# A two-layer encoder trunk with 32 experts: ten places for expert weights, gate and up in one transfer

## The chip, the cores and the metric

One core of one Trainium2 chip runs the whole program in one launch. The metric is the device time of that launch in microseconds, from the first to the last instruction. Everything is float32 on the outside; a few inner products are split into two reduced parts. Expert weights come from HBM once a layer and are used once.

## The reference, cut to what matters

Two layers. Each layer mixes the tokens (three attentions, gates, one output projection), normalises, sends each of the 512 tokens to 2 of 32 experts, and normalises again.

```python
for l in range(2):
    m = hybrid_mixer(h, ...)
    h = layer_norm(alpha * h + m, ln1_g[l], ln1_b[l])
    f = grouped_moe(h, ...)              # router, then for each expert that has rows:
    #   hid = silu(xb @ w_gate[e]) * (xb @ w_up[e]);  y = hid @ w_down[e]
    h = layer_norm(alpha * h + f, ln2_g[l], ln2_b[l])
```

`w_gate[l, e]` and `w_up[l, e]` are 1024 x 512, `w_down[l, e]` is 512 x 1024: 2 MiB each, 6 MiB an expert, 192 MiB a layer.

## The kernel before, in words

The code is written engine by engine, each engine with its own program; semaphores order them. One loop over the two layers (`l`) is in every engine's program. A layer is the mixer, `output` and `route` (projection, first normalisation, router, the lists of rows), then the **expert stage**, then the second normalisation.

In the expert stage each expert has a block of 64 rows (a second block of an expert, if one overflows, comes in `overflow`, behind the stage). TensorE does for expert e: `gate_up` (L891, 32 matmuls, waits for the gate and the up weights), the transposes of the rows of expert e+1 (`turn_rows`), four transposes of the hidden rows (`turn_hidden`), and `down` (L906, 16 matmuls, waits for the down weights). ScalarE does the silu and half of the copies, VectorE the product and the other copies. GpSimd gathers the rows of e+2 out of `h_rows` in HBM (`gather_rows`) and scatters the results of e to `y_halves` (`scatter_rows`); its transfers have a queue of their own, q0, while SP's go through q1.

SP alone issues the weight loads, in the order of its program, and waits before each until the place is free. There are **eight places** of 16 KB a partition (`XRING`, `expert_slot`, L405): four in `ring`, two in `xslot` (over `hT_hi`, `hT_lo`), one at the start of `scr`, and `wslot` (over `w_hi`, `w_lo`). Gate, up and down of expert 0, then of expert 1 and so on go round these places; piece n + 8 goes out when piece n was used: a gate or an up when `gate_up` is done, a down when `down` is done. The first eight go out as places come free during the mixer's end: two when the last attention is done, two at the end of the gating, two when the output projection is done (all `ring` places hold its weights until then), two after the router. The stage is a loop of four turns of eight experts (`EPT`, `NTURN`).

The host lays each weight out so that a partition reads one run of 16 KB (`rows_together`).

`norm_params` on GpSimd loads the parameters of a normalisation (two transfers of 512 KB): those of the second one right after the rows were written to `h_rows`, before the gathers.

Of the kernel before, what the change touches and what calls it, by code (L numbers as in the profile page):

```python
# [26 lines left out]
P = 128  # L27
T = 512
NT = T // P
D = 1024  # L30
# [34 lines left out]
EPT = 8  # L65
# [3 lines left out]
XRING = RING + 4  # L69
PIECE = 4096  # L70
CROWS = 72
UNIT = PIECE // 4
# [71 lines left out]
def trunk(nc, book, ins, out):  # L144
    (x, positions, ln_in_g, ln_in_b, w_in, b_forget, diff_lam, diff_norm_g, w_br, w_o, ln1_g, ln1_b,
     w_router, b_router, w_gate, w_up, w_down, ln2_g, ln2_b,
# [5 lines left out]
    with ExitStack() as ctx:  # L152
# [77 lines left out]
        ln_g, ln_b = scr[:, 4096:5120], scr[:, 5120:6144]  # L230
        xin = [scr[0:C, 7424:8448], scr[0:C, 8448:9472]]
        ysb = [scr[:, 9472:9984], scr[:, 16640:17152]]
        got = [[scr[:, 6144 + (2 * t + k) * 1024:6144 + (2 * t + k + 1) * 1024] for k in range(2)] for t in range(NT)]
        xT = [scr[:, 10240 + n * KD * C:10240 + (n + 1) * KD * C].rearrange("p (k c) -> p k c", c=C) for n in range(2)]
        act_g = [scr[C:2 * C, 11264 + n * DE:11264 + (n + 1) * DE] for n in range(2)]
        hid = [scr[C:2 * C, 12288 + n * DE:12288 + (n + 1) * DE] for n in range(2)]
        hidT = [scr[:, 13312 + n * FE * C:13312 + (n + 1) * FE * C].rearrange("p (k c) -> p k c", c=C) for n in range(2)]
# [22 lines left out]
        row_hot = scr[:, 6144:6144 + 2 * NT * C].rearrange("p (k t c) -> p k t c", k=2, c=C)  # L260
        blk_val = scr[:, 6656:6656 + 2 * NT * NBLK].rearrange("p (k t b) -> p k t b", k=2, b=NBLK)
        empty, second, y_at, x_at = (scr[:, 7168 + NBLK * n:7168 + NBLK * (n + 1)] for n in range(4))
# [93 lines left out]
        slots += [xslot[:, 0, :], xslot[:, 1, :], scr[:, 0:PIECE], wslot[:, :]]  # L356
# [47 lines left out]

        def expert_slot(e, m):  # L405

            return (6, 7, 0, MRING, 1, 2, 4, 5)[(3 * e + m) % XRING]

# [16 lines left out]
        with nc.Block() as block:  # L425

            def over_load(sp, one, j, b):
# [4 lines left out]
                for s, w in enumerate((w_gate, w_up, w_down)):  # L432
                    src = w[one, bass.ds(e, 1)].rearrange("o q p c -> p (o q c)")
                    sp.dma_start(ring[:, s, :], src).then_inc(over_w.sem, over_w.tick(by=16))
# [36 lines left out]
            def _(sp):  # L471
# [15 lines left out]
                for src, dst in ((c_bf16, cb[:, :]),  # L487
                                 (w_router.rearrange("(k p) e -> p k e", p=P), wr.rearrange("p (k e) -> p k e", e=NEXP)),
                                 (b_router.partition_broadcast(P), br[:, :]),
                                 (ln_in_g.partition_broadcast(P), ln_g),  # L490
                                 (ln_in_b.partition_broadcast(P), ln_b)):
# [4 lines left out]
                with sp.Fori(0, DEPTH) as l:  # L496
# [44 lines left out]
                    def expert_piece(n, key, e):  # L541

                        s, m = expert_slot(n // 3, n % 3), n % 3
                        src = (w_gate, w_up, w_down)[m][one, e].rearrange("o q p c -> p (o q c)")
                        sp.dma_start(slots[s], src).then_inc(land[s].sem, land[s].tick(key, 16))

                    def used(n, i=NTURN - 1):

                        multiplied(("y", n // 3) if n % 3 == 2 else ("gu", n // 3), i)


                    for n in range(XRING):
                        if n == 0:
                            multiplied(("o", "s", NSTEP - 1))
                        elif n == 1:
                            multiplied(("g", "s", KD - 1))
                        elif expert_slot(n // 3, n % 3) < MRING:
                            released([p_ for p_ in pieces if in_slot[p_] == expert_slot(n // 3, n % 3)][-1])
                        elif expert_slot(n // 3, n % 3) == MRING:
                            sp.wait_ge(y_ready.sem, y_ready.at("y", l))  # L560
                            alone(sp)
                        else:
                            multiplied("router")
                        expert_piece(n, ("first", n), slice(n // 3, n // 3 + 1))
                    with sp.Fori(0, NTURN - 1) as i:
                        book.scope = "pair"
                        for n in range(3 * EPT):
                            used(n, i)
                            after = n + XRING
                            expert_piece(after % (3 * EPT), None, bass.ds(i * EPT + after // 3, 1))  # L570
                    book.scope = "tail"
                    for n in range(3 * EPT - XRING):
                        used(n)
                        after = n + XRING
                        e = (NTURN - 1) * EPT + after // 3
                        expert_piece(after, None, slice(e, e + 1))
# [3 lines left out]
                    for n in range(2):  # L580
                        sp.wait_ge(y_stored[n].sem, y_stored[n].at("y", l))
                        alone(sp)
# [21 lines left out]
            def _(pe):  # L604
# [286 lines left out]
                def gate_up(n, slots, b):  # L891

                    wg, wu = cols(slots[0]), cols(slots[1])
# [12 lines left out]
                def down(n, s, b):  # L906

                    w = cols(s, FE)
# [14 lines left out]
                def expert_turn(l, i):  # L923

                    def piece_landed(e, m):
                        s, n = expert_slot(e, m), 3 * e + m

                        pe.wait_ge(land[s].sem, land[s].at(("first", n % XRING), l) + i * land[s].total["pair"]
                                   + 16 * (n // XRING))
                        return s  # L930
# [1037 lines left out]
```

## Time and profile before

| what | value |
|---|---|
| time, median of 3 runs | 2485.87 us (2482.28 to 2487.8) |
| profiled execution, span | 2486.3 us |
| TensorE matmul busy | 2107.3 us, 85% |
| HBM read | 524.66 MB |
| expert stage of layer 1, first `gate_up` to the end of the last `down` | 723.65 to 1221.58 us |
| expert stage of layer 2, the same | 1946.57 to 2446.41 us |
| mean of the DMA rate in the span | 218 GB/s |

The span of the profiled execution is the time from its first to its last instruction, and there is nothing to add around it: it is within 0.5 us of the median. The page divides the span into 40 slices of 62 us; two stretches of eight slices with a DMA rate near 410 GB/s are the two expert stages. Names of places in the SP view come from the addresses; inside the loop the weight named in a row is that of the first turn.

### The profile page before, as it was taken

How to read it: one execution, taken by the hardware profiler on the slowest of the kernel's cores; microseconds unless marked ns; L12 is line 12 of the kernel's file. 1: busy time of each engine (PE TensorE's matmuls, PEld its weight loads, DVE VectorE, ACT ScalarE, POOL GpSimd, SP SyncE). 2: the span in 40 equal slices, each digit the busy share in tenths (PEclk: the TensorE clock that was granted, in tenths of full speed). 3: DMA queues.
4: the chain of work that ended last, by engine and by line, in shares of the span. 5: the costliest groups of instructions: out<-in, count | busy, mean ns of one | idle time of the engine just before them, and what ended most of it. 6: DMA issues, size and time to landing. Idle time of an engine off the chain costs nothing.

```text
span 2486.3 us, 29712 instructions
## 1 busy us (share of the span) xinstructions
PE 2107.3 (85%) x9820; PEld 1191.1 (48%) x9820; DVE 911.2 (37%) x1764; ACT 549.5 (22%) x1168; POOL 227.7 (9%) x369
## 2 busy tenths in 40 slices
PE   4999998999958888788579999999998698778882
PEld 3776775776433223222257767757744232222231
DVE  5765644544331111011268564544434211110114
ACT  2344244143010100000033422533421000000000
POOL 0000001000011111111100000100001111111112
PEclk9999998999979989899879999999999798998996
DMA  5211410413269999999632114114143699999993
GB/s 184 91 69 35 136 68 35 136 69 119 93 238 408 400 413 409 407 417 414 251 124 102 35 68 136 35 69 135 46 175 137 265 400 410 410 407 407 419 410 129
DMA packets 96860, 541.44 MB, mean 218 GB/s; under 512 B 19011, under 2 KB 21827, under 8 KB 72161
## 3 DMA queue, kind: packets, MB, share of 16 engines
q1 hardware_dynamic: 76576, 504.75, 51.3%
q0 software_dynamic: 12864, 25.20, 2.9%
q10 hardware_dynamic: 7296, 9.97, 1.6%
q8 instruction: 62, 1.02, 0.2%
q14 instruction: 62, 0.50, 0.1%
HBM read 524.66 MB, written 23.07 MB: 220 GB/s over the span
## 4 chain that ended last, share of the span: by engine, by line
PE 57%; DMA 20%; DVE 11%; issue 6%; ACT 3%; ACTq 1%; POOL 1%; DVEq 0%; SPq 0%; POOLq 0%
PE ps L895 11%; DMA xslot<-in_w_up 9%; PE ps L637 7%; PE ps L639 7%; PE ps L638 7%; PE ps L911 7%; PE ps L823 5%; PE ps L837 4%; DMA ring<-in_w_up 3%; DMA wslot<-in_w_up 3%; DMA scr<-in_w_up 3%; PE ps L739 2%; PE ps L790 2%; DMA scr<-scr 2%; PE ps L761 2%
## 5 line engine op out<-in xcount | busy, mean ns | idle before, releaser
L1736 DVE TENSOR_TENSOR scr<-scr,ps 64x512 f32<-64x512 f32 x64 | 44.2, 691 | 876.5 <-ACT scr L1215 876.5
L637 PE MATMUL ps<-hT_lo,w_hi 128*128 128x512 f32 (+1 forms) x832 | 339.1, 408 | 22.3 <-DVE w_lo L1273 14.3
L639 PE MATMUL ps<-hT_hi,w_hi 128*128 128x512 f32 (+1 forms) x832 | 327.0, 393 | 0.0
L638 PE MATMUL ps<-hT_hi,w_lo 128*128 128x512 f32 (+1 forms) x832 | 326.2, 392 | 0.0
L895 PE MATMUL ps<-ring,scr 128*64 128x512 f32 x512 | 240.8, 626 | 39.8 <-issue 21.2
L1019 ACT ACTIVATE scr<-ps 128x512 f32<-128x512 f32 (+3 forms) x334 | 151.9, 456 | 503.5 <-PE ps L911 400.0
L896 PE MATMUL ps<-ring,scr 128*64 128x512 f32 x512 | 238.5, 621 | 0.0
L1039 ACT ACTIVATE w_hi<-ring 128x1024 fp32r<-128x1024 f32 x124 | 130.6, 1053 | 392.1 <-PE ps L639 319.6
L1273 DVE TENSOR_TENSOR w_lo<-ring,w_hi 128x1024 fp32r<-128x1024 f32 x124 | 150.8, 1216 | 106.7 <-ACT w_hi L1039 99.5
L637 PEld LDWEIGHTS ps<-hT_lo,w_hi 128*128 128x128 f32 (+1 forms) x832 | 156.8, 188 | 63.7 <-issue 13.9
L823 PE MATMUL ps<-scr,ring 128*128 128x512 f32 x384 | 170.6, 606 | 3.3 <-ACT scr L1019 3.3
L639 PEld LDWEIGHTS ps<-hT_hi,w_hi 128*128 128x128 f32 (+1 forms) x832 | 156.4, 188 | 35.4
L638 PEld LDWEIGHTS ps<-hT_hi,w_lo 128*128 128x128 f32 (+1 forms) x832 | 157.1, 189 | 31.7 <-issue 1.0
L895 PEld LDWEIGHTS ps<-ring,scr 128*64 128x64 f32 x512 | 72.0, 144 | 195.8 <-issue 195.8
L1215 ACT ACTIVATE scr<-ps 64x512 f32<-64x512 f32 x64 | 37.6, 588 | 552.6 <-PE ps L896 552.6
L895 PE MATMUL ps<-xslot,scr 128*64 128x512 f32 x256 | 127.9, 658 | 35.8 <-DMA xslot<-in_w_up 25.3
L911 PE MATMUL ps<-ring,scr 128*64 128x512 f32 x512 | 138.6, 691 | 18.8 <-DVE scr L1742 18.8
L1121 ACT ACTIVATE scr<-ps,small 128x128 f32<-128x128 f32 (+1 forms) x192 | 99.5, 524 | 172.3 <-DVE small L1424 172.0
L1424 DVE TENSOR_REDUCE small<-ps 128x2 f32<-128x256 f32 (+1 forms) x96 | 78.7, 822 | 155.4 <-PE ps L750 95.0
L896 PE MATMUL ps<-xslot,scr 128*64 128x512 f32 x256 | 127.1, 654 | 0.0
L823 PEld LDWEIGHTS ps<-scr,ring 128*128 128x128 f32 x384 | 74.1, 195 | 96.4 <-issue 96.4
L837 PE MATMUL ps<-ring,scr 128*128 128x512 f32 x256 | 111.3, 593 | 3.4 <-DVE scr L1488 3.4
(223 smaller groups left out, 2848.8 us busy)
## 6 DMA issues: line engine op xcount, KB each, us to landing
ring<-in_w_down SPq DMA_DIRECT2D x32, 2048.0 KB, 28.5
ring<-in_w_gate SPq DMA_DIRECT2D x32, 2048.0 KB, 33.6
ring<-in_w_up SPq DMA_DIRECT2D x32, 2048.0 KB, 33.3
ring<-in_w_in SPq DMA_DIRECT2D x30, 2048.0 KB, 8.1
xslot<-in_w_gate SPq DMA_DIRECT2D x16, 2048.0 KB, 32.3
xslot<-in_w_up SPq DMA_DIRECT2D x16, 2048.0 KB, 31.7
xslot<-in_w_down SPq DMA_DIRECT2D x16, 2048.0 KB, 27.6
scr<-in_w_gate SPq DMA_DIRECT2D x8, 2048.0 KB, 30.6
```

What stands on the lines that cost most here:

```text
L637: mm(out, a[0], b[1], start=first, stop=False)
L638: mm(out, a[1], b[0], start=False, stop=False)
L639: return mm(out, a[0], b[0], start=False, stop=last)
L823: ins = mm(bank[c % 4].t, wb[:, k, c * P:(c + 1) * P], oT[:, k, :], start=(k == 0), stop=(k == KB - 1))
L837: ins = mm(bank[b].t, yT[:, k, tok(t)], w[:, k % KB, half * 512:(half + 1) * 512], start=(k == 0), stop=(k == KD - 1))
L895: mm(bank[b].t[0:C, :], xT[n][:, k, :], wg[:, k, :], start=(k == 0), stop=(k == KD - 1))
L896: ins = mm(bank[b].t[C:2 * C, :], xT[n][:, k, :], wu[:, k, :], start=(k == 0), stop=(k == KD - 1))
L911: ins = mm(bank[b].t[half * C:(half + 1) * C, :], hidT[n][:, f, :], w[:, f, half * 512:(half + 1) * 512], start=(f == 0), stop=(f == FE - 1))
L1019: nc.scalar.activation(dst, src, ACT.Copy, scale=scale).then_inc(bank[b].read, 1)
L1039: nc.scalar.activation(unit_part(w_hi, name, q), raw_unit(name, q), ACT.Copy).then_inc(hi_ready.sem, hi_ready.tick((name, q)))
L1121: nc.scalar.activation(pbuf[:, n % 2, j, 0:W], bank[b].t[:, 0:W], ACT.Exp, bias=neg_max[n % 2][:, j:j + 1], accum_out=psum_row[n % 2][:, j ...
L1273: V.tensor_tensor(unit_part(w_lo, name, q), raw_unit(name, q), unit_part(w_hi, name, q).bitcast(F32), ALU.subtract).then_inc(lo_ready.sem, ...
```

## The change

`w_gate` and `w_up` become one array `w_gate_up`, in which a partition holds its 16 KB of gate and, behind it, its 16 KB of up. One transfer of 4 MiB loads both. There are four double places for these pairs (two in `ring`, one in `xslot`, one at `scr[:, 0:8192]`), taken in turn by e modulo 4, and two single places for down (`wslot` and `scr[:, 8192:12288]`), by e modulo 2: ten times 16 KB instead of eight. Pair e + 4 goes out when `gate_up` of e is done, down e + 2 when `down` of e is done. The loop of four turns is unrolled to 32 experts (`EPT = NEXP`). Small tiles in `scr` move to make room, among them the parameters of the normalisations; as the second one's now share columns with a pair place, they are loaded by GpSimd after the store of expert 28 (`LN2_AFTER`). SP also waits for the last two gathers before it loads results over their tiles.

```diff
-EPT = 8
+EPT = NEXP
...
-XRING = RING + 4
+XRING = RING + 6
...
+LN2_AFTER = 28
...
+        pair_slots = [(6, scr[:, 0:2 * PIECE]), (0, ring[:, 0:2, :].rearrange("p s c -> p (s c)")),
+                      (2, ring[:, 2:4, :].rearrange("p s c -> p (s c)")),
+                      (4, xslot[:, :, :].rearrange("p s c -> p (s c)"))]
+        down_slots = [(7, wslot[:, :]), (9, scr[:, 2 * PIECE:3 * PIECE])]
+        NPAIR, NDOWN = len(pair_slots), len(down_slots)
         def expert_slot(e, m):
-            return (6, 7, 0, MRING, 1, 2, 4, 5)[(3 * e + m) % XRING]
+            return pair_slots[e % NPAIR] if m == 0 else down_slots[e % NDOWN]
...
+                    multiplied(("g", "s", KD - 1))
+                    expert_piece(0, 1)
+                    sp.wait_ge(y_ready.sem, y_ready.at("y", l))
+                    alone(sp)
+                    multiplied(("m", NT - 1, 1))
+                    expert_piece(0, 0)
+                    expert_piece(1, 0)
+                    expert_piece(1, 1)
+                    expert_piece(2, 0)
+                    multiplied("router")
+                    expert_piece(3, 0)
...
+                    for e in range(EPT):
+                        if e + NPAIR < EPT:
+                            multiplied(("gu", e))
+                            expert_piece(e + NPAIR, 0)
+                        if e + NDOWN < EPT:
+                            multiplied(("y", e))
+                            expert_piece(e + NDOWN, 1)
...
-                    norm_params("ln2", ln2_g, ln2_b, l)
...
                             store(e)
+                            if e == LN2_AFTER:
+                                norm_params("ln2", ln2_g, ln2_b, l)
```

SP's program before, from the second weight load to the seventh. `bank6_full` is the end of the last gating projection, `y_ready` the gated sum, `bank7_full` the end of the output projection, `bank4_full` the router's product:

```order
L545 DMA wslot<-in_w_up 128x4096 [waits bank6_full]
L502 REGISTER_ALU
L545 DMA ring<-in_w_down 128x4096 [waits bank3_full]
L560 ISA
L545 ISA [waits y_ready]
L545 DMA ring<-in_w_gate 128x4096
L502 REGISTER_ALU
L545 DMA ring<-in_w_up 128x4096 [waits bank7_full]
L545 DMA ring<-in_w_down 128x4096 [waits bank7_full]
L502 ISA
L545 ISA [waits bank4_full]
L545 DMA xslot<-in_w_gate 128x4096
```

The same place in the changed program, from the first weight load:

```order
L552 ISA [waits bank6_full]
L552 DMA wslot<-in_w_down 128x4096
L556 ISA
L509 ISA [waits y_ready]
L552 ISA [waits bank7_full]
L552 DMA scr<-in_w_gate_up 128x8192
L552 ISA
L552 DMA ring<-in_w_gate_up 128x8192
L552 ISA
L552 DMA scr<-in_w_down 128x4096
L552 ISA
L552 DMA ring<-in_w_gate_up 128x8192
```

Four pieces were out ahead of the wait for the output projection (`bank7_full`), now one is; seven pieces' worth go out together behind it, and the fourth pair follows after the router.

The end of the stage in SP's program before (`bank2_full` and `bank4_full` are filled by `gate_up` of even and odd experts, `bank6_full` and `bank7_full` by `down`):

```order
L545 ISA [waits bank4_full]
L545 DMA ring<-in_w_gate 128x4096
L502 REGISTER_ALU
L545 DMA ring<-in_w_up 128x4096 [waits bank7_full]
L502 REGISTER_ALU
L545 DMA ring<-in_w_down 128x4096 [waits bank2_full]
L545 ISA [waits bank2_full]
L545 DMA ring<-in_w_gate 128x4096
L502 REGISTER_ALU
L545 DMA xslot<-in_w_up 128x4096 [waits bank6_full]
L502 REGISTER_ALU
L545 DMA xslot<-in_w_down 128x4096 [waits bank4_full]
```

And in the changed program:

```order
L552 ISA [waits bank4_full]
L552 DMA xslot<-in_w_gate_up 128x8192
L509 REGISTER_ALU
L552 ISA [waits bank7_full]
L552 DMA scr<-in_w_down 128x4096
L509 REGISTER_ALU
L552 ISA [waits bank6_full]
L552 DMA wslot<-in_w_down 128x4096
L509 REGISTER_ALU
L552 ISA [waits bank7_full]
L552 DMA scr<-in_w_down 128x4096
```

Before, the last three loads are gate, up and down of expert 31; now the pair of expert 31 comes first, and the downs of experts 29, 30 and 31 follow it.

## Rows read from the trace of the kernel before

**Rows 1.** Page, part 2: busy tenths in 40 slices of the span

```profile
PE   4999998999958888788579999999998698778882
DMA  5211410413269999999632114114143699999993
GB/s 184 91 69 35 136 68 35 136 69 119 93 238 408 400 413 409 407 417 414 251 124 102 35 68 136 35 69 135 46 175 137 265 400 410 410 407 407 419 410 129
```

**Rows 2.** Windows: length, busy (instructions) by engine, PE clock, DMA share, GB/s

```profile
640.00:660.00 20.00, 20.00 (x54) 9.34 (x53) 9.73 (x15) 1.09 (x2) 3.13 (x3) 1.00 0.06 26
720.00:740.00 20.00, 15.95 (x72) 6.13 (x74) 2.50 (x4) 0.98 (x2) 2.82 (x5) 0.78 0.35 122
740.00:760.00 20.00, 18.51 (x87) 7.14 (x85) 1.72 (x3) 1.39 (x3) 3.58 (x6) 0.91 1.00 408
960.00:980.00 20.00, 17.05 (x86) 6.63 (x84) 3.52 (x6) 3.06 (x4) 1.17 (x2) 0.91 1.01 428
```

**Rows 3.** Timeline of SP: start, length, line, transfer; expert loads 4, 5, 8, 9

```profile
627.99 0.33 SPq L545 DMA_DIRECT2D ring<-in_w_gate  x1
685.95 0.33 SPq L545 DMA_DIRECT2D ring<-in_w_up  x1
...
698.85 0.33 SPq L545 DMA_DIRECT2D xslot<-in_w_up  x1
733.52 0.34 SPq L545 DMA_DIRECT2D scr<-in_w_down  x1
```

**Rows 4.** Chain that ended last: start, length, what; layer 1, then layer 2's end

```profile
718.29 3.00 DMA scr<-h_rows,scr
...
835.79 34.03 DMA xslot<-in_w_up
...
1145.59 32.50 DMA scr<-in_w_up
...
1217.91 3.67 PE ps L911 x16
...
2403.24 27.91 DMA xslot<-in_w_up
...
2441.04 5.37 PE ps L911 x16
```

**Rows 5.** Timeline of PE: first gate_up, down of 0 and 7, gate_up of 31

```profile
723.65 1.11 PE L895 MATMUL ps<-scr 128*64 128x512 f32 x1 [1.14 <-DVE scr L1725]
...
735.76 3.65 PE L911 MATMUL ps<-ring,scr 128*64 128x512 f32 x16 [0.52 <-DVE scr L1742]
...
831.99 3.65 PE L911 MATMUL ps<-xslot,scr 128*64 128x512 f32 x16 [0.62 <-DVE scr L1742]
...
1208.28 0.61 PE L895 MATMUL ps<-ring,scr 128*64 128x512 f32 x1 [0.25 <-DMA xslot<-in_w_up]
```

**Rows 6.** DMA view: packets; queue (packets, MB, share); issues (count, KB, us to landing)

```profile
DMA packets 96860, 541.44 MB, mean 218 GB/s; under 512 B 19011, under 2 KB 21827, under 8 KB 72161
...
q8 instruction: 62, 1.02, 0.2%
...
ring<-in_w_in SPq DMA_DIRECT2D x30, 2048.0 KB, 8.1
ring<-in_w_br SPq DMA_DIRECT2D x6, 2048.0 KB, 7.6
...
h_rows<-h POOLq DMA_DIRECT2D x8, 512.0 KB, 3.4
...
scr<-in_ln_b POOLq DMA_DIRECT2D x4, 512.0 KB, 13.6
...
scr<-h_rows,scr POOLq DMA_INDIRECT x68, 8.6
```

More of the change, by code:

```diff
@@ L259, in trunk @@
         wts, rank, quo, bas, slotf, r8a, r8b, wsum = k8
-        row_hot = scr[:, 6144:6144 + 2 * NT * C].rearrange("p (k t c) -> p k t c", k=2, c=C)
-        blk_val = scr[:, 6656:6656 + 2 * NT * NBLK].rearrange("p (k t b) -> p k t b", k=2, b=NBLK)
-        empty, second, y_at, x_at = (scr[:, 7168 + NBLK * n:7168 + NBLK * (n + 1)] for n in range(4))
+        row_hot = scr[:, 12800:12800 + 2 * NT * C].rearrange("p (k t c) -> p k t c", k=2, c=C)
+        blk_val = scr[:, 13312:13312 + 2 * NT * NBLK].rearrange("p (k t b) -> p k t b", k=2, b=NBLK)
+        empty, second, y_at, x_at = (scr[:, 13696 + NBLK * n:13696 + NBLK * (n + 1)] for n in range(4))
         x_idx = scr[0:C, 16384:16384 + NBLK].bitcast(U32)
@@ L552, in _ @@
[L552 to L570, printed above, removed]
-                    book.scope = "tail"
[L572 to L576, printed above, removed]
+                    def expert_piece(e, m):
+                        (s, dst), w = expert_slot(e, m), (w_gate_up, w_down)[m]
+                        src = w[one, slice(e, e + 1)].rearrange("o q p c -> p (o q c)")
+                        sp.dma_start(dst, src).then_inc(land[s].sem, land[s].tick(("piece", e, m), 16))
@@ L889, in turn_rows, with gate_up @@
                     return ins
-                def gate_up(n, slots, b):
-                    wg, wu = cols(slots[0]), cols(slots[1])
+                def gate_up(n, both, b):
+                    wg, wu = (both[:, m * PIECE:(m + 1) * PIECE].rearrange("p (k c) -> p k c", k=KD) for m in range(2))
                     for k in range(KD):
@@ L904, in turn_hidden, with down @@
                     return ins
-                def down(n, s, b):
-                    w = cols(s, FE)
+                def down(n, piece, b):
+                    w = piece.rearrange("p (k c) -> p k c", k=FE)
                     for f in range(FE):
@@ L925, in piece_landed @@
                     def piece_landed(e, m):
[L926 to L930, printed above, removed]
+                        s, dst = expert_slot(e, m)
+                        pe.wait_ge(land[s].sem, land[s].at(("piece", e, m), l))
+                        return dst
                     for e in range(EPT):
@@ L935, in expert_turn @@
                         free(n, l, i)
-                        slots = [piece_landed(e, m) for m in range(2)]
+                        gate_and_up = piece_landed(e, 0)
                         free(2 + 2 * n, l, i)
-                        filled(gate_up(n, slots, 2 + 2 * n), 2 + 2 * n, ("gu", e))
+                        filled(gate_up(n, gate_and_up, 2 + 2 * n), 2 + 2 * n, ("gu", e))
                         expert_rows(e + 1, xin_land[(e + 1) % 2].start(l, i) + 16 * ((e + 1) // 2), l, i)
@@ L1786, in norm_params @@
                 def norm_params(key, g, b, l):
-                    for src, dst in ((g, ln_g), (b, ln_b)):
+                    for src, dst in zip((g, b), ln_params[key]):
                         pool.dma_start(dst, src[bass.ds(l, 1), :].rearrange("o c -> (o c)").partition_broadcast(P)
```

55 lines of the change are left out of this document (26 added, 29 removed).

## Prediction, on record before the changed kernel was run

> **What bounds the kernel now.** I read the page's slices first [rows 1]: two plateaus, slices 13 to 19 and 33 to 39, where DMA is at nine tenths or more and the rate near 410 GB/s. They are the expert stages, 500 us each, 40% of the span, and the only places that the change touches. The windows at 20 us say the same closer up: a DMA share of 1.00 or 1.01 from 740 us on, while TensorE is busy 17 to 18.5 of 20 us [rows 2].
>
> TensorE sets the pace at first: `down` of expert 0 starts at 735.76 and of expert 7 at 831.99, 13.75 us an expert, with no wait for a weight [rows 5]. Then the weights are late. The chain [rows 4] goes through transfers: the load issued at 835.79 lands at 869.82, the one issued at 1145.59 at 1178.09. In SP's list these are loads 32 and 89 of 96, so 57 loads take 308.3 us: **5.41 us a piece, 16.2 us an expert**, against the 13.75 that TensorE needs. At the end `gate_up` of expert 31 still starts on its up weights, at 1208.28 [rows 5], and the stage is over 13.3 us later, at 1217.91 + 3.67 [rows 4]. In layer 2 the same last load lands at 2431.15 and `down` ends at 2446.41: 15.3 us.
>
> So more places cannot raise the pace of the stage: the eight already keep the queue full. Three things can move its end: when the stream starts and whether it pauses, its rate, and what TensorE has left when the last weights land.
>
> **1. The start of the stream.** Before, four pieces go out before 628 us, two at 686, two until 698.85, and the ninth only at 733.52, when `gate_up` of expert 0 is done [rows 3]. DMA is nearly idle meanwhile, 122 GB/s over 720 to 740; it is idle at 640 to 660 too, at 26 GB/s [rows 2]. With ten places the first pause can close, but the order of the loads gives up the second: a pair needs both halves of its place, and only one down goes out ahead of the output projection. At 686 us nine pieces are left to load, 18.9 MB, plus 0.5 MB of rows written to `h_rows` and two gathers of 64 rows (0.5 MB): 19.9 MB at 410 GB/s are 48.6 us, so ten pieces are in at 686 + 2 + 48.6 = 736.6. (The 2 us are the 7.6 us of a lone 2 MB load [rows 6] less 5.41.)
>
> The first gather then runs beside this stream. Alone it took 3.0 us [rows 4]; the median of all, mostly beside the stream, is 8.6 us [rows 6]. I take 5.6 us more. `gate_up` of expert 0 and the first release move from 733.5 to 739.1, past 736.6, so the stream goes on with ten pieces done at 739.1 where it went on with eight at 733.5: 2 x 5.41 - 5.6 = **5.2 us earlier**. Bounds: 9.8 earlier if the gather isn't slowed (then 736.6 decides against 735.5); 0.4 later if it is slowed twice as much. The last write of rows, 3.4 us [rows 6], is slowed too; 11 us more are covered, as it goes out near 691 and the gather waits for the router's lists until 718. ScalarE's scaling of `h` behind it still ends before the first silu.
>
> **2. The moved parameters.** The two transfers of 512 KB after expert 28 now fall into the stream, where before they lay ahead of the pause: 1.05 MB at 410 GB/s, **2.6 us later**; 0 if they land behind the downs. Their landing (up to 13.6 us [rows 6]) is hidden: over 30 us of experts lie before the normalisation.
>
> **3. The end of the stage.** In SP's list of the changed program, pair e + 2 stands ahead of down e, and the last three loads are downs 29, 30, 31. While loads are late, TensorE therefore waits in front of `down`, no longer of `gate_up`. Down 29 is piece 94, down 31 piece 96. When piece 94 lands, TensorE has still `down` of 29 (about 0.5 + 3.65) and two whole experts at 13.75: 31.65 us. Before, it waited last for piece 95 and had one expert left, 14.3 us on the mean of the two layers. So 31.65 - 5.41 - 14.3 = **11.9 us later**. The two last downs (10.8 us) land inside these 31.65, unseen. Bounds: 0, if the stream gets so fast that TensorE no longer waits at 29; 18, if the clock is low in the three downs (5.37 instead of 3.67 [rows 4], 1.7 each) and the quicker layer 1 is the measure.
>
> **4. The rate.** No row shows a run of 32 KB. Rows that bear on it: 2 MB in runs of 2 KB land in 8.1 us, in runs of 4 KB in 7.6 [rows 6]; halving the runs of each of 16 engines from 64 to 32 gave 0.5 us, 16 ns a run. Per expert the change saves 8 runs an engine, 0.13 us, 4 us a layer. As 16 KB runs are already long and the DMA share is full I take half, **2 us earlier**. Bounds: 4 later, as nothing shows such runs, and 19.6 earlier, if the stream ran at the 428 GB/s of the best window [rows 2] instead of 410 (4.2% of 86 x 5.41 = 465 us).
>
> The Trainium skill (DMA: Bandwidth & Descriptors, Anatomy of one DMA — SWDGE (gpsimd) path) fits 2.0 us plus bytes / 436e3 to each transfer. By that, two loads of 2 MB cost 13.6 us and one of 4 MB 11.6, 2 us an expert or 128 us in all. The trace disagrees for a filled queue: a piece comes every 5.41 us, less than the 6.8 that the fit gives it.
>
> **5. At nothing.** 64 fewer issues of 0.33 us on SP, which waits most of the time. The unrolled program is fetched once through instead of looped: 62 fetches of 16 KB now, 0.2% of the engines' time or 80 us of one engine [rows 6]; as many again, spread over 16 engines, are 5 us in all at most, in the shade of the stream. TensorE's waits at the turns of the old loop lie inside the wait for weights. SP's new wait for the last gathers ends before the last scatter, for which it waits anyway. Gathers and scatters have two experts, 27 us, of slack.
>
> **Sum.** A layer: -5.2 + 2.6 + 11.9 - 2 = +7.3; two layers +14.6. From the profiled execution's own 2486.3: 2500.9; the median of the runs is 0.4 lower, so **2500.5 us**, 0.6% slower. Own range 2490 to 2514.
>
> **Rivals.**
>
> *Faster: the long runs lift the rate.* Place: the 86 pieces after the first release. At 428 GB/s a layer is 7.3 + 2 - 19.6 = -10.3, and the time 2466. It decides from a rate 2% better (9.3 of 465 us): there the change costs nothing, 2486. For it: 428 occurs in a window. Against: DMA shares of 1.01 at 408 as at 428 say that the engines do not idle, and other traffic explains slow windows.
>
> *Faster: each transfer's fixed part is paid in the queue.* A lone load takes 7.6 us, 2.2 more than 5.41. Merging two would save 2.2 x 64 = 141 us: 2364. Against it stands the full DMA share, in which there is no pause to save.
>
> *Slower still: long runs hold up GpSimd's queue.* If a gathered row waits for a run of the other queue in each engine and that run is twice as long, the gather takes 5.6 us more again, term 1 becomes +0.4 and the time 2512. For it: 3.0 us becomes 8.6 beside the stream. Against: two thirds of the bytes only are in long runs. By the Trainium skill (DMA: Bandwidth & Descriptors, Queues, rings and completion order) an engine drains a whole packet of one queue before it turns to another. By that this rival's 2512 holds, if a run of 32 KB is one packet; of 16 KB runs the trace agrees so far: 96,860 packets less 72,161 under 8 KB leave 24,699, near the 192 x 128 runs of expert weights.
>
> *The runs are cut.* If 32 KB goes as two packets of 16 KB, term 4 is 0 and the time 2504.5, inside my range.
>
> **Chances.** Forecast (with cut runs) 0.58; gather twice as slow 0.13; rate lifted 0.27, of which 0.17 is clearly faster and 0.10 near 2%; fixed part 0.02. A measurement of this kernel tells about 0.2%, 5 us, from no change. The upper two are slower, save 0.05 of the forecast, whose low end meets 2491; with 0.03 more for a gather not slowed and an early end, faster is 0.22, same 0.15, slower 0.63. For 8 in 10 the range takes the forecast, the slow gather and the upper half of the lifted rate: 2474 to 2515.
>
> **What would show it.** Step 1: loads without a pause from 686 to the mid 730s, GB/s over 720 to 740 well above 122, the first gather at 8 us, `gate_up` of expert 0 from about 729. Step 2: `ln` parameters from GpSimd near the end of the stage. Step 3: waits on a down transfer in front of L909 from the middle of the stage; after the last such wait, two experts without one; the stage ending 7 us later after its start at 686. Step 4: GB/s on the plateau within 1% of 410. It is wrong if the plateau runs above 418 GB/s, if TensorE never waits for a down, or if loads pause in the stage.

## The result and the profile after

| | before | after |
|---|---|---|
| time, median of 4 runs each | 2485.26 us (2482.28 to 2487.8) | **2513.17 us** (2506.5 to 2518.1) |
| span of the profiled execution | 2486.3 us | 2512.4 us |
| layer 1: first load behind the output projection to the end of the last `down` | 685.95 to 1221.58, 535.6 us | 683.32 to 1232.29, 549.0 us |
| layer 2: the same | 1908.20 to 2446.41, 538.2 us | 1921.63 to 2472.25, 550.6 us |

The ratio is **1.011, 95% interval 1.009 to 1.013**: the change makes the kernel 1.1% slower. The two expert stages are 13.3 and 12.4 us longer, 25.7 of the 26.1 us between the two spans. The direction is the predicted one and the time lies inside the range, near its upper end; the size is not the predicted one (27.9 us where 14.6 were forecast), so one term or more must be wrong.

The page of the changed kernel, to be read against [rows 1, 6]: the slices of DMA and its rate, the packets, and the two groups of `down` (line, engine, names, shapes, count; busy time and mean ns of one; idle time ahead and what ended most of it).

```profile
DMA  5211410412189999999532114114114999999983
GB/s 196 77 68 34 134 68 34 134 68 85 67 368 400 407 410 400 406 416 396 187 118 101 34 69 133 40 67 130 68 51 188 379 397 408 405 406 402 418 341 119
DMA packets 87676, 541.90 MB, mean 216 GB/s; under 512 B 17986, under 2 KB 20802, under 8 KB 71136
...
L909 PE MATMUL ps<-scr 128*64 128x512 f32 x512 | 162.0, 790 | 66.8 <-DMA scr<-in_w_down 60.6
...
L909 PE MATMUL ps<-wslot,scr 128*64 128x512 f32 x512 | 158.2, 775 | 56.5 <-DMA wslot<-in_w_down 51.7
```

The plateaus begin one slice earlier, in slices 12 and 32, at 368 and 379 GB/s where 238 and 265 stood [rows 1]: the stream fills the pause. They are no higher for it. The last two lines are the new wait: TensorE idles 112 us in all for down weights in front of L909. The packets of 8 KB or more are 87,676 less 71,136, 16,540: that is 64 pairs x 128 partitions and 64 downs x 128 partitions (16,384) and the 156 fetches of program. So **a run of 32 KB is recorded as one packet**; the runs are not cut.

Windows of 20 us, with the columns of [rows 2], the first three over the same stretches:

```profile
720.00:740.00 20.00, 12.03 (x52) 4.97 (x52) 2.40 (x4) 0.59 (x1) 1.87 (x4) 0.67 0.69 257
740.00:760.00 20.00, 18.46 (x85) 6.78 (x87) 1.71 (x3) 1.78 (x3) 2.92 (x6) 0.91 0.99 405
960.00:980.00 20.00, 17.12 (x83) 6.39 (x81) 1.72 (x3) 1.78 (x3) 3.06 (x6) 0.95 0.99 396
1180.00:1200.00 20.00, 14.71 (x65) 5.09 (x64) 2.69 (x5) 1.26 (x3) 3.72 (x7) 0.83 0.86 346
1200.00:1220.00 20.00, 17.99 (x86) 7.15 (x87) 2.46 (x5) 1.78 (x3) 3.37 (x5) 0.91 0.42 156
```

Over 720 to 740 the rate is 257 GB/s, where it was 122. In the last two windows the stream runs dry, 0.86 and then 0.42 of the DMA engines' time, while TensorE still has 32 us of work behind 1200.

SP's timeline of the changed kernel, loads of layer 1, against [rows 3]: the down of expert 0, the first pair and the last ahead of the stage, the first load of a place that came free, and the last five.

```profile
590.68 0.34 SPq L552 DMA_DIRECT2D wslot<-in_w_down  x1
683.32 0.34 SPq L552 DMA_DIRECT2D scr<-in_w_gate_up  x1
...
695.06 0.33 SPq L552 DMA_DIRECT2D xslot<-in_w_gate_up  x1
737.82 0.33 SPq L552 DMA_DIRECT2D scr<-in_w_gate_up  x1
...
1158.81 0.33 SPq L552 DMA_DIRECT2D wslot<-in_w_down  x1
1165.68 0.33 SPq L552 DMA_DIRECT2D xslot<-in_w_gate_up  x1
1172.83 0.33 SPq L552 DMA_DIRECT2D scr<-in_w_down  x1
1191.72 0.33 SPq L552 DMA_DIRECT2D wslot<-in_w_down  x1
1206.49 0.33 SPq L552 DMA_DIRECT2D scr<-in_w_down  x1
```

The first place comes free 54.5 us after 683.32; before it was 47.6 us after 685.95. The last loads are down 28, pair 31, and downs 29, 30, 31, and the last two of these can only be asked for at 1191.72 and 1206.49, when a down place is free: this is why the stream runs dry.

The chain of the changed kernel (start, length, what), against [rows 4]:

```profile
715.03 10.50 DMA scr<-h_rows,scr
...
1158.81 25.92 DMA wslot<-in_w_down
1184.94 6.52 PE ps L909 x16
```

The first gather takes 10.50 us where it took 3.00. TensorE's timeline, against [rows 5]: the first rows turned, `down` of expert 0, the last four downs of layer 1, and down 29 of layer 2 (in brackets the idle time ahead and what ended it).

```profile
725.66 1.09 PE L885 MATMUL ps<-cf,scr 64*128 64x64 f32 x8 [12.90 <-DMA scr<-h_rows,scr]
...
740.05 5.35 PE L909 MATMUL ps<-wslot,scr 128*64 128x512 f32 x16 [0.53 <-DVE scr L1739]
...
1184.94 6.52 PE L909 MATMUL ps<-wslot,scr 128*64 128x512 f32 x16 [3.57 <-DMA wslot<-in_w_down]
1200.89 5.35 PE L909 MATMUL ps<-scr 128*64 128x512 f32 x16 [0.62 <-DVE scr L1739]
1215.56 3.65 PE L909 MATMUL ps<-wslot,scr 128*64 128x512 f32 x16 [0.53 <-DVE scr L1739]
1228.64 3.65 PE L909 MATMUL ps<-scr 128*64 128x512 f32 x16 [0.62 <-DVE scr L1739]
...
2438.32 6.18 PE L909 MATMUL ps<-scr 128*64 128x512 f32 x16 [2.25 <-DMA scr<-in_w_down]
```

In layer 1 the last wait for a weight ends at 1184.94, in front of down 28, and 47.4 us of TensorE's own work follow; before, 13.3 us followed the last wait. The scatters on GpSimd's queue (the last number is the median from issue to landing, 8.1 us before):

```profile
y_halves<-scr POOLq DMA_INDIRECT x64, 11.0
```

**A layer's account from these rows.** From 683.32, layer 1 is 54.50 us to the first free place, 447.12 us until the 91st piece (down 28) is in, which is 81 pieces behind the first ten, and 47.35 us to the end. Before it was 47.57 us, then 474.76 us for 87 pieces (up 31 is the 95th, 8 were in), and 13.30 us. A piece took 5.457 us before and takes 5.520 now. So the start is 6.93 us later with two pieces more in (2 x 5.457): **-4.0**. The pace over 81 pieces is **+5.1**. The end is 34.05 us longer, less the four pieces (21.83) that no longer lie ahead of the last wait: **+12.2**. Together 13.3. Layer 2, whose last wait is at down 29, the 94th piece, gives -5.9, +4.9 and +13.5 in the same way: 12.4.

This count goes by the piece that is waited for, and not by bytes. What SP's queue q1 moved in layer 1 up to the last wait and from there to the end of the stage (packets, MB, share), first before (733.52 to 1208.28 and 1208.28 to 1221.58 us), then in the changed kernel (737.82 to 1184.94 and 1184.94 to 1232.29 us):

```profile
q1 hardware_dynamic: 12654, 184.33, 94.7%
...
q1 hardware_dynamic: 18, 0.23, 4.0%
```

```profile
q1 hardware_dynamic: 7920, 173.72, 95.3%
...
q1 hardware_dynamic: 432, 6.64, 36.0%
```

A piece is 2.097 MB. Before, 87.9 pieces were moved by the last wait where 87 are counted; in the changed kernel it was 82.8 where 81 are counted, since much of what stands behind down 28 in the queue (pair 31 and down 29) had been moved when down 28 was in. By bytes a piece took 5.40 us in both, so the stream of layer 1 was not slower up to its last wait, the +5.1 is about nothing, and the end is some +17 instead of +12.2: 6.41 MB more were left for behind the last wait, 3.1 pieces or 16.5 us, and 34.05 less 16.5 is 17.5. In layer 2 the +4.9 holds the parameters of the normalisation, which there were asked for ahead of the last wait.

The rate by itself is best read in the middle of the stage, in 400 us of full DMA share:

```profile
760.00:1160.00 400.00, 327.42 (x1502) 122.42 (x1500) 42.81 (x75) 29.66 (x50) 58.86 (x100) 0.89 1.01 407
```

It is 407 GB/s there and 406 over 1980 to 2380 us of layer 2, where the kernel before has 409 in both: 0.5 and 0.7% less, or 2.3 and 3.4 us of 465.

So the start is near its forecast, the end is near it or above it by the way of counting, and the rate is on the wrong side by a little: the forecast had it at -2. The experiments ask what the long runs cost, and whether the end is really the order of the pieces.

### The profile page after: what moved, and what is told of

It reads as the page before. It is cut to its first block, busy times and chain, and to the rows that moved or that the text cites. A ratio compares the mean times of both kernels' runs of the same rounds, so it can differ in the third digit from the quotient of the medians.

```text
span 2512.4 us, 29230 instructions
## 1 busy us (share of the span) xinstructions
PE 2117.3 (84%) x9820; PEld 1198.6 (48%) x9820; DVE 910.5 (36%) x1764; ACT 542.2 (22%) x1162; POOL 228.2 (9%) x369
## 2 busy tenths in 40 slices
DMA packets 87676, 541.90 MB, mean 216 GB/s; under 512 B 17986, under 2 KB 20802, under 8 KB 71136
## 4 chain that ended last, share of the span: by engine, by line
PE 51%; DMA 28%; DVE 10%; issue 5%; ACT 3%; ACTq 1%; POOL 1%; SPq 0%; DVEq 0%; POOLq 0%
DMA wslot<-in_w_down 14%; DMA scr<-in_w_down 11%; PE ps L909 8%; PE ps L635 7%; PE ps L637 7%; PE ps L636 7%; PE ps L821 5%; PE ps L893 5%; PE ps L835 4%; PE ps L737 2%; PE ps L788 2%; DMA scr<-scr 2%; PE ps L759 2%; ACTq L1060 1%; DVE small L1398 1%
## 5 line engine op out<-in xcount | busy, mean ns | idle before, releaser
L893 PE MATMUL ps<-ring,scr 128*64 128x512 f32 x512 | 224.9, 592 | 0.0
L894 PE MATMUL ps<-ring,scr 128*64 128x512 f32 x512 | 224.9, 592 | 0.0
L909 PE MATMUL ps<-scr 128*64 128x512 f32 x512 | 162.0, 790 | 66.8 <-DMA scr<-in_w_down 60.6
L909 PE MATMUL ps<-wslot,scr 128*64 128x512 f32 x512 | 158.2, 775 | 56.5 <-DMA wslot<-in_w_down 51.7
L909 PEld LDWEIGHTS ps<-scr 128*64 128x64 f32 x512 | 51.4, 179 | 152.9 <-issue 152.9
L893 PE MATMUL ps<-scr 128*64 128x512 f32 x256 | 117.2, 612 | 1.9 <-DVE scr L1722 1.9
```

What stands on the lines that cost most here:

```text
L893: mm(bank[b].t[0:C, :], xT[n][:, k, :], wg[:, k, :], start=(k == 0), stop=(k == KD - 1))
L894: ins = mm(bank[b].t[C:2 * C, :], xT[n][:, k, :], wu[:, k, :], start=(k == 0), stop=(k == KD - 1))
L909: ins = mm(bank[b].t[half * C:(half + 1) * C, :], hidT[n][:, f, :], w[:, f, half * 512:(half + 1) * 512], start=(f == 0), stop=(f == FE - 1))
```

## The experiments

Each was timed in turns with the kernel before (median 2484.74, 2484.5 and 2485.85 us in the three sets). The differences below are to that median.

### One transfer or two: e1_two_loads

Everything of the change stays, but a pair comes in two transfers from two arrays, each with runs of 16 KB.

```diff
-                        (s, dst), w = expert_slot(e, m), (w_gate_up, w_down)[m]
-                        src = w[one, slice(e, e + 1)].rearrange("o q p c -> p (o q c)")
-                        sp.dma_start(dst, src).then_inc(...)
+                        s, dst = expert_slot(e, m)
+                        for part, w in enumerate(((w_gate, w_up), (w_down,))[m]):
+                            src = w[one, slice(e, e + 1)].rearrange("o q p c -> p (o q c)")
+                            sp.dma_start(dst[:, part * PIECE:(part + 1) * PIECE], src).then_inc(...)
```

> The changed kernel, but each pair comes in two transfers of 2 MB from two arrays, in runs of 16 KB; places, their order and all waits stay. Theory (order of the loads): the end of the stage, 24 of the 28 us lost, is untouched; at most the some 8 us that the slower stream costs come back: 2505 to 2513, and the waits in front of the down products stay. Rival (long runs slow the stream): all comes back, 2485 to 2490, and the stream's pace goes from 16.4 to 16.0 us an expert or less.

Measured: 2498.04 us (2494.56 to 2509.04), ratio 1.0065 (1.004 to 1.0089), +13.3 us. Half of the loss is gone, with more transfers and not fewer. Both forecasts missed: it lies between the two.

### The same transfer with short runs: e2_short_runs

The host puts all gate blocks of an expert ahead of all up blocks, so that the one transfer of 4 MB has two runs of 16 KB a partition.

```diff
-        [rows_together(np.asarray(inputs[k])) for k in ("w_gate", "w_up")], 3))
+        [rows_together(np.asarray(inputs[k])) for k in ("w_gate", "w_up")], 2))   # np.stack
```

> The changed kernel with one transfer of 4 MB a pair as it is, but gate and up in two blocks one behind the other, so that a run is 16 KB. It tells the length of a run from the count of transfers. Theory: 2505 to 2513, as with two transfers. Rival (long runs): 2485 to 2490. If two transfers are quick and this is slow, it is the size of the transfer and not the run.

Measured: 2498.96 us (2495.31 to 2502.86), ratio 1.0059 (1.0038 to 1.0081), +14.2 us, as e1, and again between the two forecasts. So the number of transfers does not matter and **the length of the runs costs about 14 us**. Its rows: the packets on the page, the first gather in the chain, and down 29 in TensorE's timeline.

```profile
DMA packets 95869, 541.91 MB, mean 217 GB/s; under 512 B 17986, under 2 KB 20802, under 8 KB 71136
```

```profile
712.58 7.83 DMA scr<-h_rows,scr
```

```profile
1191.87 3.65 PE L913 MATMUL ps<-scr 128*64 128x512 f32 x16 [1.60 <-DMA scr<-in_w_down]
```

There are 8,193 packets more than in the changed kernel, near one for each of its 64 x 128 = 8,192 long runs. The first gather takes 7.83 us, not 10.50; the first place comes free 51.4 us after the output projection, not 54.5; and the 84 pieces from there to down 29 take 5.480 us each (5.523 in layer 2 of the changed kernel, where the last wait is also at down 29). The rate over 760 to 1160 and 1980 to 2380 us is 409 GB/s, as before the change. The stage of layer 1 is 541.5 us, 7.5 less than with long runs.

### Are the runs slow, or does GpSimd's queue make them so: e7_tiny_long and e8_tiny_short

In the changed kernel and in e2 each gather and each scatter is cut to one row, with all waits around it kept; the experts' rows are not computed on. So the two kernels differ in the runs alone, with next to nothing on the other queue.

```diff
-                            gather_rows(e % 2, xin_land[e % 2], "x")
+                            pool.dma_start(xin[e % 2][0:1], h_rows[e:e + 1, :]).then_inc(
+                                xin_land[e % 2].sem, xin_land[e % 2].tick("x", 16))
...
-                            scatter_rows(n, y_stored[n], "y")
+                            pool.dma_start(y_halves[e:e + 1, :], ysb[n][0:1]).then_inc(
+                                y_stored[n].sem, y_stored[n].tick("y", 16))
...
-                            sp.dma_start(got[t][k], y_of[t, k])
+                            sp.dma_start(got[t][k], h_rows[tok(t), :])
```

> The changed kernel with GpSimd's transfers of the experts' rows taken out of the stream: each gather and each scatter (64 rows of 4 KB, 128 rows of 2 KB) becomes a plain transfer of a single row, with the same waits around it, and the combination reads h_rows in place of y_halves; so the rows of the experts are not computed on. Judged against e8_tiny_short, which has the same with runs of 16 KB. Theory (runs of 32 KB cost time because the two queues get into each other's way): the 14 us between the changed kernel and e2_short_runs fall to under 5 us. Rival (long runs are slower for the stream by themselves): 10 us or more stay. Both kernels become up to 80 us faster (0.5 MB of 6.5 MB per expert is gone): 2420 to 2500 us.

> e2_short_runs (one transfer for a pair, runs of 16 KB) with each gather and each scatter of the experts' rows cut to a single row, as in e7_tiny_long, and the combination reading h_rows; the rows of the experts are not computed on. Theory (the queues get into each other's way): within 5 us of e7_tiny_long. Rival (long runs are slower by themselves): at least 10 us below it. 2420 to 2495 us.

Measured: 2414.91 us (2410.89 to 2416.34) with long runs and 2413.81 (2411.55 to 2416.51) with short ones. **The 14 us are gone**: the two are 1.1 us apart, within the 5 that the theory asked for. Both fell below their ranges, so the rows cost more than was expected. Two windows of 200 us in the middle of the stage, first of e7_tiny_long:

```profile
760.00:960.00 200.00, 176.56 (x858) 67.76 (x856) 24.00 (x42) 16.63 (x28) 18.73 (x56) 0.94 1.01 430
960.00:1160.00 200.00, 170.66 (x812) 65.24 (x808) 22.28 (x39) 16.04 (x27) 19.21 (x56) 0.92 0.99 420
```

and of e8_tiny_short:

```profile
760.00:960.00 200.00, 175.24 (x850) 67.83 (x852) 25.08 (x45) 16.64 (x28) 19.21 (x57) 0.94 1.01 427
960.00:1160.00 200.00, 169.66 (x799) 64.58 (x798) 22.28 (x39) 16.04 (x27) 18.53 (x54) 0.91 0.98 417
```

TensorE is nearer to being the bound here (176 of 200 us), which could hide a small difference; but the DMA engines are at 0.98 or more in all four windows, TensorE still waits for downs, in layer 1 until 1150.21 and 1153.74 us, and the long runs move as many bytes as the short ones. So runs of 32 KB are not slow by themselves here; they cost time beside another queue. The first gather of each, which is one row of 4 KB here, is later beside long runs (chain of e7, then of e8):

```profile
713.43 6.72 DMA scr<-h_rows
```

```profile
716.07 5.45 DMA scr<-h_rows
```

The medians to landing of all 68 gathers say the same (e7, then e8). The last line is one gather of e8 that went out at 1167.71, when the stream of layer 1 was over (DMA share 0.04 over 1166 to 1172 us):

```profile
scr<-h_rows POOLq DMA_DIRECT2D x68, 4.0 KB, 6.8
```

```profile
scr<-h_rows POOLq DMA_DIRECT2D x68, 4.0 KB, 5.5
...
scr<-h_rows POOLq DMA_DIRECT2D x1, 4.0 KB, 1.7
```

The same transfer of a row of 4 KB lands in 1.7 us with nothing beside it, in 5.5 beside runs of 16 KB and in 6.8 beside runs of 32 KB. So most of it is waiting for the stream. As an estimate, at 410 GB/s over 16 engines a run of 16 KB keeps its engine for 0.64 us and one of 32 KB for 1.28.

The Trainium skill (DMA: Bandwidth & Descriptors, Queues, rings and completion order) says that an engine drains a whole packet of one queue before it turns to another. The trace agrees in direction: beside packets of twice the size each small transfer above lands later, 6.72 us for 5.45 and 10.50 for 7.83. The wait is longer than one packet, though: 5.5 less 1.7 is 3.8 us, six times the estimate for a run of 16 KB. What the rest of it is, no run here shows.

### The order of the pieces at the end: e9_hold_long and e10_hold_short

The changed kernel, and e2, with two requests held back: pairs 30 and 31 are asked for behind downs 28 and 29.

```diff
+HOLD = 26
...
-                        if e + NPAIR < EPT:
+                        if e + NPAIR < EPT and e < HOLD:
                             multiplied(("gu", e))
                             expert_piece(e + NPAIR, 0)
                         if e + NDOWN < EPT:
                             multiplied(("y", e))
                             expert_piece(e + NDOWN, 1)
+                        if HOLD <= e < EPT - NPAIR:
+                            expert_piece(e + NPAIR, 0)
```

> The changed kernel with the order of four requests turned round at the end of each layer: pairs 30 and 31 are asked for behind downs 28 and 29 and no longer ahead of them; runs stay 32 KB. In the changed kernel TensorE's last wait for a weight ends at down 28 (1184.94 us) and 47.4 us of its own work follow, while all pieces are in by about 1212. Theory (the end costs what the order of the pieces leaves TensorE to do alone): down 28 comes a pair (10.8 us) earlier, the waits then go on to down 30, and each layer ends 6 to 9 us earlier: 2497 us (2494 to 2502). Rival (the loss lies in the rate of the stream and in the gather, and the waits only move): 2509 to 2516 us. Where the waits go on to the end, the last wait should be at down 30 or gate_up 31 and some 30 us or less should follow it.

> e2_short_runs (one transfer of 4 MB for a pair, runs of 16 KB) with the same order as in e9_hold_long: pairs 30 and 31 behind downs 28 and 29. If the two causes (long runs beside GpSimd's queue, 14 us; the order of the pieces at the end, 12 to 18 us) add up, it is at 2483 us (2479 to 2489), level with the kernel before. If only the runs count, it stays at 2495 to 2502 us.

Measured: with long runs 2503.64 us (2497.93 to 2506.72), ratio 1.0067 (1.0048 to 1.0087), +17.8. With short runs 2487.83 (2486.58 to 2498.02), ratio 1.0012 (0.9999 to 1.0024), +2.0, within its forecast of 2479 to 2489; its profiled execution took 2498.02, 10 us above the median, so no rows of it are shown. Beside the kernel before, in us:

| | pairs 30, 31 ahead | pairs 30, 31 behind downs 28, 29 |
|---|---|---|
| runs of 32 KB | +27.9 (the change) | +17.8 (e9) |
| runs of 16 KB | +14.2 (e2) | +2.0 (e10) |

The two causes add: the runs are worth 13.7 and 15.8, the order of four requests 10.1 and 12.2, and without either the change is within 0.3% of the kernel before. But e9 was forecast at 2494 to 2502, and the waits did not go on to down 30. TensorE's timeline of e9, downs 27 to 31 of layer 1:

```profile
1167.16 3.65 PE L912 MATMUL ps<-scr 128*64 128x512 f32 x16 [1.60 <-DMA scr<-in_w_down]
1180.13 3.65 PE L912 MATMUL ps<-wslot,scr 128*64 128x512 f32 x16 [0.53 <-DVE scr L1742]
1193.21 3.65 PE L912 MATMUL ps<-scr 128*64 128x512 f32 x16 [0.62 <-DVE scr L1742]
1206.19 5.34 PE L912 MATMUL ps<-wslot,scr 128*64 128x512 f32 x16 [0.53 <-DVE scr L1742]
1220.96 3.65 PE L912 MATMUL ps<-scr 128*64 128x512 f32 x16 [0.62 <-DVE scr L1742]
```

The last wait is now at down 27, and TensorE works 57.5 us without one. Down 28 starts at 1180.13, 4.8 us earlier than in the changed kernel, and that, with a cheaper down 28 (3.65 instead of 6.52 us), is the whole gain of the layer, which ends at 1224.61 instead of 1232.29 (0.8 us of it is that the stage began at 682.53 and not at 683.32): from there TensorE itself is the bound at 13.0 to 14.8 us an expert. The loss at the end is not one late piece but TensorE's work that no piece can shorten: by the order of the queue it had waited for downs while pairs of later experts lay ready.

### Other splits of the ten places: e3_three_pairs

Three places for pairs, still with long runs, and four for downs.

```diff
-        down_slots = [(7, wslot[:, :]), (9, scr[:, 2 * PIECE:3 * PIECE])]
+        down_slots = [(8, scr[:, PIECE:2 * PIECE]), (7, wslot[:, :]), (6, scr[:, 0:PIECE]),
+                      (9, scr[:, 2 * PIECE:3 * PIECE])]
```

> Ten places again and runs of 32 KB, but three pair places and four down places, so that downs go out four experts ahead and pairs three; downs of experts 1 and 2 go out ahead of the output projection. Theory: TensorE waits in front of gate_up again and has one expert left behind the last wait instead of three downs; 24 us come back, 2486 to 2492. Rival (long runs slow the stream): stays at 2508 to 2515.

Measured: 2506.22 us (2500.56 to 2507.76), ratio 1.0078 (1.0049 to 1.0107), +21.5: it missed the theory's 2486 to 2492 by 14 us and lies just below the rival's 2508 to 2515. Its downs run ahead, and now pair 31 is the last piece of all (first `gate_up` and `down` of expert 31):

```profile
1215.30 1.11 PE L896 MATMUL ps<-ring,scr 128*64 128x512 f32 x1 [3.87 <-DMA ring<-in_w_gate_up]
...
1227.54 5.25 PE L912 MATMUL ps<-scr 128*64 128x512 f32 x16 [0.62 <-DVE scr L1742]
```

The last weight is used from 1215.30 on, 17.5 us ahead of the end. The gain at the end is eaten by what I had left out: the 96th piece is waited for where before it was the 95th; the first gather takes 11.95 us; the long runs' pace stays, 5.51 us a piece over the 86 from 741.09.

### Ten places of 16 KB in the old order: e4_ten_singles, e5_singles_ln2_last, e6_eight_unrolled

What is left of the change is the two places: gate, up and down go round ten single places in the order of use, with the unrolled program, the moved tiles and the late ln2 parameters of the change.

```diff
-XRING = RING + 4
+XRING = RING + 6
...
+        places = [(6, scr[:, 0:PIECE]), (7, wslot[:, :]), (0, ring[:, 0, :]), (3, ring[:, 3, :]), (1, ring[:, 1, :]),
+                  (2, ring[:, 2, :]), (8, scr[:, PIECE:2 * PIECE]), (9, scr[:, 2 * PIECE:3 * PIECE]),
+                  (4, xslot[:, 0, :]), (5, xslot[:, 1, :])]
...
-            return (6, 7, 0, MRING, 1, 2, 4, 5)[(3 * e + m) % XRING]
+            return places[(3 * e + m) % XRING]
```

> Ten places of 16 KB with the moved tiles and the unrolled loop of the change, but every gate, up and down by itself and the loads in the order of use, four of them ahead of the output projection as before. Theory: the stream goes on with ten pieces instead of eight and the end is as before: 8 us a layer earlier for the two pieces less a slower first gather, 2.6 later for the moved parameters, 2475. Rival (the unrolled program's fetches or the moved tiles cost the time): 2500 or more.

Measured: **2470.36 us** (2467.46 to 2473.67), ratio 0.9936 (0.9912 to 0.9959), 14.4 us faster than the kernel before. It beats both kernels. The first gather (chain) is as short as before, since four pieces go out ahead of the output projection and the ten are nearly all in by then (98 GB/s over 710 to 730 us); TensorE waits last for up 31 (its timeline):

```profile
713.17 2.96 DMA scr<-h_rows,scr
```

```profile
1195.93 1.11 PE L895 MATMUL ps<-ring,scr 128*64 128x512 f32 x1 [3.49 <-DMA ring<-in_w_up]
```

e2 has the same ten places, the same moved tiles and the same runs of 16 KB, but split by kind, and is 28.6 us slower. Ten of these are at the start: the first place comes free 51.4 and 52.1 us after the first load behind the output projection in the two layers of e2, 47.3 and 46.1 in e4. The other 18.6 lie in the stage and at its end, and the four requests of e10 win 12.2 of them back.

The same kernel with eight places (`XRING = RING + 4`, without the two in `scr`) tells what the rest of it costs.

> e4_ten_singles with eight places in place of ten: all that the change moves (the unrolled program, the moved tiles, the ln2 parameters late in the stage) stays, the places are as many and as large as before. Theory: what makes e4_ten_singles 15 us faster than the kernel before is the two places, each worth about one piece (5.4 us) at the start of each layer: this one is level with the kernel before, 2481 to 2488 us. Rival: the gain is the unrolled program's or the moved tiles': 2468 to 2476 us.

Measured: 2488.62 us (2488.1 to 2494.64), ratio 1.0023 (1.0012 to 1.0034), 4.1 us slower than before, just outside the 2481 to 2488 forecast. So the two places are worth 18 us here, a little under two pieces a layer (2 x 2 x 5.46 = 21.8), and what else the change moves (the unrolled program, the tiles, the late parameters) costs some 4 us in all.

The last one asks for the ln2 parameters behind expert 31 instead of 28.

```diff
-LN2_AFTER = 28
+LN2_AFTER = 31
```

> The ten single places of e4_ten_singles with one number changed: the ln2 parameters (two transfers of 512 KB) are asked for behind the scatter of expert 31 and no longer behind that of expert 28. Theory: in e4_ten_singles they lie in the stream ahead of the last pieces for which TensorE still waits, so behind the last scatter each layer ends up to 2.6 us earlier: 2465 us (2463 to 2471). Rival: they are too late for the normalisation then and put a new wait there, or they were hidden before: 2470 us or more.

Measured: 2471.94 us (2466.62 to 2473.81), ratio 0.9944 (0.9931 to 0.9958): no different from e4, as the rival had it. In its trace up 31 is waited for until 1195.31, 85 pieces behind the first free place at 730.45, 5.469 us each where e4 has 5.504; the end does not show it, as it is given back behind the stage. There the loads of the experts' results wait for the same DMA engines as the parameters, which were asked for at 1211.47 (chain of e5, then of e4):

```profile
1213.37 7.14 DMA scr<-y_halves
```

```profile
1217.88 3.58 DMA scr<-y_halves
```

That is 3.6 us later in layer 1; in layer 2 the same step takes 6.06 us where e4 has 3.62.

## Why the prediction was right, and where it was wrong

| step, a layer (counted by pieces) | predicted | layer 1 | layer 2 |
|---|---|---|---|
| 1. start of the stream | -5.2 | -4.0 | -5.9 |
| 2. moved parameters | +2.6 | in the pace | in the pace |
| 3. end of the stage | +11.9 | +12.2 | +13.5 |
| 4. rate | -2 | +5.1 | +4.9 |
| sum | +7.3 | +13.3 | +12.4 |

**Step 1, right.** Loads run without a pause to 730 us and ten pieces are in when the first place comes free. The first gather was slowed more than taken, to 10.50 us and not 8.6; TensorE's first rows come at 725.66. The two gathers carry less than the 0.5 MB taken: the pages of e2 and e8 differ by 16.4 MB over 64 experts, so a gather and a scatter together move 0.26 MB. That is 0.6 us of the 48.6 and changes nothing.

**Step 2, wrong in layer 1.** The two transfers were asked for at 1194.45, behind the last wait for a weight (1184.94), and cost it nothing; I had counted on a last wait at down 29. In layer 2 they go out at 2430.26, 8 us ahead of it, and are part of the +4.9. The price itself was near, as far as layer 1 of one execution each can say: where they lie in the stream (e4, asked for at 1168.49) a piece takes 5.504 us, behind it (e5) 5.469, which is 3.0 us over 85 pieces against 2.6.

**Step 3, right in mechanism, near in size.** The wait did move in front of `down`. It ended at down 28 in layer 1 and at down 29 in layer 2, with 47.4 and 33.9 us left, and not 31.65; since fewer pieces then lie ahead of it, the sum by pieces comes out alike, +12.2 and +13.5. By bytes layer 1 is nearer +17, close to the bound of 18 that was given for dear downs; the first two behind the wait did take 6.52 and 5.35 us. That the order of the pieces is a cause is shown by e9 and e10, which change only four requests and win 10 to 12 us of the kernel's time; that it is the rest of the end too is argued from e4, which has the order of use throughout.

**Step 4, the one that failed.** "As 16 KB runs are already long and the DMA share is full I take half, 2 us earlier", bounded by 4 later. The long runs brought nothing and cost 13.7 us against e2, some 7 a layer. Of this the rate is the smaller part: 407 and 406 GB/s instead of 409 are 2 to 3 us later, on the wrong side but inside the bound; the +5.1 and +4.9 of the table are outside it only because they count pieces and hold the parameters of layer 2. The rest lies in other steps: the first place comes free 3.1 us later than in e2 in layer 1 and 0.7 in layer 2, and the remainder, behind that, is not told apart here. The price came from a row on fixed cost per run, and the experiments showed that the length of a run has another price, which that row cannot hold: what waits on the other queue. With the other queue nearly empty the two lengths are alike (e7, e8). The gap between the forecast, +14.6, and the +27.9 measured is about as large as this price, in part by luck: without a term for the rate the forecast was +18.6, and e2, with short runs, is at +14.2. My own sign for this step, a plateau within 1% of 410 GB/s, was too coarse: 1% of the 465 us is 4.65 us, more than the term, and the plateaus read 396 to 418.

**The rivals.** The rate was not lifted, and the queue held no fixed part to be saved: e1, with 64 transfers more than e2, takes the same time (2498.04 and 2498.96 us). The runs are not cut. The rival that long runs hold up GpSimd's queue gave 2512 and names the mechanism that decided, but it had it in one place only, the first gather (10.50 us against the 14.2 that it asked for). So its number, 1 us from the measured one, is luck: it needs +0.4 at the start, which measured -4.0 and -5.9. The mechanism is at work all through the stage: the scatters land in 11.0 us instead of 8.1, and the rate is a little lower. How small transfers that wait longer make the stream slower, when they are not waited for themselves, no run here shows.

## What to carry to other kernels

In this kernel more places in the prefetch ring paid only with the pieces in the order of use (e4, 0.6% faster): with two places split off for one kind of piece, the engine waits for that kind while others lie ready, and has that much work of its own left when the stream is over. Count what the engine still has to do behind its last wait, and count which piece that wait is for. And before making the runs of a large stream longer, look at what small transfers run beside it: merging the transfers saved nothing here, as the queue was full anyway, and the doubled runs cost 14 us.

## What was not expected of the hardware

- A run of 32 KB is one packet in the records, and doubling it from 16 KB slows the transfers of another queue: the first gather from 7.83 to 10.50 us, single rows of 4 KB from a median of 5.5 to 6.8. With next to nothing on that queue it makes no difference to the stream, 430 and 420 GB/s against 427 and 417.
- A single row of 4 KB lands in 1.7 us when the stream is over and in 5.5 beside it (e8): the wait is most of it.
- The gathered and scattered rows of an expert are 0.26 MB (541.91 MB on the page of e2 less 525.50 on that of e8, over 64 experts), 4% of its 6.55 MB, and cost twice that: without them e8 is 85 us faster than e2, 42 us a layer, which is 8% of its stage of 541.5. The same DMA share of 1.01 moves 427 GB/s without them and 406 with them (760 to 960 us).
- After waits of 3.57 and 2.25 us a `down` took 6.52 and 6.18 us, where the shortest take 3.65, and the granted clock of the window from 1180 to 1200 us is 0.83, between its two levels of 2.4 and 1.2 GHz. But a down takes 5.35 us at times without a wait ahead (1200.89), and 3.65 at times after one of 1.60 (e9, 1167.16): what the short waits cost in clock is not told apart here. On the mean the dear stretch went with the wait: a `down` takes 5.00 us in the changed kernel (320.2 us for 64) and 4.26 before (272.4), a `gate_up` 14.2 (909.2) where it took 15.2 (972.7).
